# Identity products in TensorE's waits of a hybrid decoder step

**Profile.** One profiled execution on the slowest core, in us unless ns is written; L12 is line 12 of the kernel. 1 busy time (PEld: TensorE's weight loads), 2 busy tenths in 40 slices (PEclk: granted clock), 3 DMA queues, 4 the chain that ended last, 5 costly groups with the idle time before them and its releaser, 6 DMA issues. The chain is left out here.

```text
span 1865.1 us, 23110 instructions
## 1 busy us (share of the span) xinstructions
PE 1711.6 (92%) x8254; PEld 1260.1 (68%) x8254; DVE 1058.0 (57%) x2038; ACT 634.5 (34%) x1145; POOL 137.2 (7%) x238
## 2 busy tenths in 40 slices
PE   6799999999999999998588796899999999959998
PEld 1587877877787778774476695444545545858886
DVE  0377656864687558745258666665555542843332
ACT  3424445342634253324142362333333333121010
POOL 3111110000000000000232000000000001200000
PEclk9799999999999999999689755999999998559999
DMA  8537575454545464645473101101001001424331
GB/s 275 193 115 243 195 235 194 159 185 169 192 154 202 161 181 166 209 153 167 98 206 101 33 26 30 47 27 30 16 6 29 0 1 55 144 94 133 131 124 58
DMA packets 142832, 230.27 MB, mean 123 GB/s; under 512 B 14502, under 2 KB 95559, under 8 KB 142278
## 3 DMA queue, kind: packets, MB, share of 16 engines
q1 hardware_dynamic: 114627, 160.72, 27.2%
q0 software_dynamic: 16560, 54.86, 8.1%
q10 hardware_dynamic: 11531, 13.22, 2.3%
HBM read 175.01 MB, written 56.15 MB: 124 GB/s over the span
## 5 line engine op out<-in xcount | busy, mean ns | idle before, releaser
L662 PE MATMUL ps<-h_hi,w_hi 128*128 128x512 f32 x832 | 341.2, 410 | 0.0
L664 PE MATMUL ps<-h_lo,w_hi 128*128 128x512 f32 x832 | 326.5, 392 | 0.0
L663 PE MATMUL ps<-h_hi,w_lo 128*128 128x512 f32 x832 | 326.0, 392 | 0.0
L2282 PE MATMUL ps<-pT,values 128*65 128x512 f32 x412 | 210.8, 594 | 0.0
L2346 ACT ACTIVATE pT<-ps 128x512 f32<-128x512 f32 x206 | 123.0, 597 | 256.8 <-PE ps L2269 157.0
L2427 DVE TENSOR_REDUCE part_max<-ps 128x1 f32<-128x512 f32 (+3 forms) x211 | 140.7, 676 | 108.9 <-PE ps L2304 50.9
L1044 DVE SCALAR_TENSOR_TENSOR c_acc<-c_u,par,c_acc 128x512 f32<-128x512 f32 x240 | 180.2, 751 | 7.1
L663 PEld LDWEIGHTS ps<-h_hi,w_lo 128*128 128x128 f32 x832 | 157.4, 189 | 35.7 <-issue 5.7
L662 PEld LDWEIGHTS ps<-h_hi,w_hi 128*128 128x128 f32 x832 | 157.5, 189 | 35.6 <-issue 5.9
L664 PEld LDWEIGHTS ps<-h_lo,w_hi 128*128 128x128 f32 x832 | 157.1, 189 | 34.3
L2930 PE MATMUL ps<-w_out_hi,y_hi 128*128 128x512 f32 (+1 forms) x272 | 107.8, 396 | 10.6 <-DVE w_out_lo L2950 10.6
(11 more groups left out here) (624 smaller groups left out, 2968.1 us busy)
## 6 DMA issues: line engine op xcount, KB each, us to landing
w_hi<-split_weights SPq DMA_DIRECT2D x78, 512.0 KB, 3.7
w_lo<-split_weights SPq DMA_DIRECT2D x78, 512.0 KB, 4.6
w_raw<-in_w_in SPq DMA_DIRECT2D x26, 512.0 KB, 4.5
split_weights<-w_hi POOLq DMA_DIRECT2D x26, 512.0 KB, 5.5
split_weights<-w_lo POOLq DMA_DIRECT2D x26, 512.0 KB, 6.2
x_in<-in_x_prompt SPq DMA_DIRECT2D x4, 2048.0 KB, 10.6
tm<-in_x_prompt SPq DMA_DIRECT2D x16, 512.0 KB, 4.5
out_y_prompt<-y_out SPq DMA_DIRECT2D x16, 512.0 KB, 2.9
```

What stands on the lines that cost most here:

```text
L662: m.matmul(out, w_hi[:, b, kk, :], hh[:, kk, :], start=(kk == 0), stop=False)
L663: m.matmul(out, w_lo[:, b, kk, :], hh[:, kk, :], start=False, stop=False)
L664: return m.matmul(out, w_hi[:, b, kk, :], hl[:, kk, :], start=False, stop=(kk == KT - 1))
L2282: m.matmul(k.ps[0:VW, 5 + b, :], k.va[:, t, b, :], pT[:, i % NPT].rearrange("p h q -> p (h q)"), start=first, stop=end).then_inc(z["pv_don ...
```

**Old kernel.**

| what | value |
|---|---|
| time, median of 3 | 1869.05 us |
| the profiled execution | 1866.68 us, its span 1865.1 us |
| TensorE busy | 1711.6 us (92%) |
| VectorE busy | 1058.0 us (57%) |
| ScalarE busy | 634.5 us (34%) |
| mean granted clock of TensorE | 0.917 |

**Reference program.**

```python
kc, vc = compress_kv(rows[:, :, 0], rows[:, :, 1], lp)          # 127 compressed blocks
s_c = einsum('nqhd,ncd->nqhc', q, kc) * scale                   # choice
p_c = masked_softmax(s_c, cvalid); o_c = einsum('nqhc,ncd->nqhd', p_c, vc)
score = where(forced, inf, where(valid, block_importance(p_c.sum(axis=2), ns), -inf))
_, idx = lax.top_k(score, 16)                                   # 16 blocks of 64 rows
...                                                             # attention: chosen blocks (o_s), window of 512 (o_w)
return gates[..., 0:1] * o_c + gates[..., 1:2] * o_s + gates[..., 2:3] * o_w
...
out = jnp.concatenate([y_a, y_b, y_c, y_d], axis=-1) @ lp['w_out']
x = x + ada_gate[:, None] * out
```

**Change tried.** A helper issues n products of the 128x128 identity with itself, in f32, into a quarter of a PSUM bank that nothing reads. It is called at these places of TensorE's program:

```diff
+def warm(k, m, bank, n):
+    for _ in range(n):
+        m.matmul(k.ps[:, bank, 2 * P:3 * P], k.ident[:, :], k.ident[:, :], start=True, stop=True)
...
# choice
+            warm(k, m, 0, 14)
             for s in range(NC + 4):
                 for step, b in ((scores, s - 1), (turn, s - 3), (values, s - 4)):
                     if 0 <= b < NC:
                         step(b)
+                        warm(k, m, 0, 1)
+            warm(k, m, 0, 18)
             pe.wait_ge(z["chosen"], 1)
# attention
+            warm(k, m, 0, 24)
             pe.wait_ge(z["ready"], 4)
# sample attention
+            warm(k, m, 1, 8)
             for i, c in enumerate((128, 192, 256, 320)):
...
             last.then_inc(z["tr0"], 1)
+            warm(k, m, 1, 8)
             pe.wait_ge(z["gm"], 1)
...
+            warm(k, m, 1, 8)
             pe.wait_ge(z["q_in"], 1)
...
             last.then_inc(z["cs_"], 1)
+            warm(k, m, 1, 8)
             for half in range(2):
...
             pool_values(0, GW, lambda n, g: win[:, n, g, HD:P])
+            warm(k, m, 4, 26)
             pe.wait_ge(z["comb"], 1)
# output
+            warm(k, m, 7, 24)
             for t in range(NC + 1):
```

**After the run.** Slower: a run takes 1.3% more time than it did.

The changed kernel takes 1892.35 us (median of 4 runs, 1889.54 to 1897.45) against 1868.58 us: a ratio of 1.0133 (95% interval 1.0112 to 1.0155), slower by 24 us. The profiled execution took 1894.5 us with a span of 1892.9. The mean granted clock went up, from 0.917 to 0.923, and the kernel got slower all the same.

The account below looks back on a forecast made before the run. It took TensorE at half clock as the bound in choice and sample attention; 17 - 3 + 6 + 8 + 2 = 30 us off 1869, eased to 1843 us since not every stretch need hold the clock; range 1818 to 1885.

Parts of the forecast that it names:

- The step that failed: Choice: 14 products at the beginning bring the clock to 1.00 and the loop holds it; 17 us less over 16 blocks.
- first wait: Beginning of choice: the products there outlast this wait, which takes some 3 us off the loop's gain.
- The steady state: Choice's loop at full clock: TensorE's work 3.2 us a block, products included; VectorE's 3.67 us sets the pace, against 4.75.
- 17 - 3 = 14: Choice: 17 us gained over 16 blocks, less some 3 us for products that outlast the first wait.
- The way to the other side: Choice and sample attention: clock stays at half; 48 loop products cost 25 us, time near 1900 us; chance of slower 0.27.
- its smaller chance: Whole kernel: chance of slower 0.27, against faster 0.68 and same 0.05.
- The wait behind the loop: Choice's end: 18 products, 4.7 us at full clock, about fill a wait of 4.4 us.
- The other terms: Outside choice's loop: gains of 6 us in attention, 8 in sample attention and 2 in output.
- the full clock at attention's beginning: Attention: 24 products (6.2 us) about fill a wait of 7.4 us; attention begins at full clock, a gain of 6 us.
- 8 us net: Sample attention: 32 products in its beginning cost 8 to 17 us, most half-clock work is won back; 8 us gained net.
- a gain of 2 us: Output: an estimated gain of 2 us.

**Why the prediction was wrong.**

The forecast was 1843 us, 26 us faster; measured were 1892.35 us, 24 us slower. The main cause: the 48 identity products inside choice's loop ran at half clock, where TensorE is the limit, and lengthened a block from 4.75 to 6.14 us. Put into the kernel before alone, they cost 16.5 us (1886.38 against 1869.84); taken out of the change alone, they gave back 20 us (1872.25 against 1892.35, on two chips whose kernels before differ by 1.3 us). They ran at half clock because TensorE waits 2.51 us for the first normalised block while the pipeline fills, and the granted clock fell from 1.00 to 0.50 in that wait. With 14 more products in it, and nothing else altered, the clock stayed at 1.00 until the loop's last blocks and the kernel took 1856.96 us. Of the 23.8 us by which choice's transposes came later, 3.0 stood before the first scores, 16.2 came up in the loop, and 4.6 in the products behind it.

- **The step that failed** was "the 14 products at the beginning bring the clock to 1.00 and the loop holds it". The first half is right: the clock is 1.00 from 1060 to 1065 us. The second failed at the wait before the first transposes, which stood in the timeline of the kernel before too (2.03 us) and which the forecast doesn't name: its "first wait" is the one before the first scores, and its 3 us for that were right (3.0 measured). The forecast spoke of the loop in its steady state; the clock was lost while it filled.
- **The steady state was read rightly in the main.** Forecast were 3.2 us of TensorE's work and 3.67 us of VectorE's pace at full clock. With the wait filled and the clock at 1.00 a block took 3.29 us in the first half and 3.60 us in the second. The 3.67 us were read from a late block; in the first half VectorE's work was less (5.41 of 10 us busy in the kernel before, or 2.6 us a block), and TensorE was the limit. VectorE's choosing then came 15.6 us earlier than before (1124.08 against 1139.72), where 17 - 3 = 14 had been forecast.
- **The way to the other side had the right mechanism for choice's loop.** It said that the clock stays at half and the loop's 48 products cost 25 us, for about 1900 us. In the trace a block's three products cost 6.14 - 4.75 = 1.39 us, 0.46 each rather than 0.52, or 22 us for 48; the two runs that isolated them gave 16.5 and 20 us, since the products of the first and the last blocks lie in part in waits. It said nothing of a rise ahead of the loop. The prediction gives no reason for its smaller chance. The profile before did show TensorE busy for 10.00 of 10 us in every stretch from 1070 to 1130 us at a clock of 0.50; one product a step didn't change that.
- **The wait behind the loop had gone.** The 18 products there were to take 4.7 us at full clock and to fill a wait of 4.4 us. With the longer loop TensorE came to them only 2.1 us before VectorE's choosing ended, and ran most of them at half clock, so they put the transposes another 4.6 us behind.
- **The other terms were too high as well.** Some 16 us were forecast from attention, sample attention and output. Without the loop's products all the others together changed the time by a ratio of 1.0011 (1.0000 to 1.0023). In attention the gain of 0.8 us before the first scores was lost again. The clock, raised by the 18 products and at 1.00 through the 24, was back at 0.50 from 1176 us and came to 1.00 only in the stretch from 1200 us, 28 us after the first scores (1172.37); in the kernel before it was at 1.00 from 1176 us, 27 us after its first scores (1149.39). So the full clock at attention's beginning, put at 6 us, lasted less than 4 us of attention, which began 23.0 us late and ended 24.6 us late. In sample attention the clock was the step that failed as well, where 8 us net had been forecast: 32 products in front put the first keys 6.5 us later relative to attention's end (31.1 less 24.6), and the full clock, which lasted until about 1612 us, gave 5 back (26.0 by the first window keys); from there to 1650 us the clock was 0.51 with TensorE busy 37.47 of 38 us. In output, put at a gain of 2 us, the first products moved from 25.8 to 29.9 us late, since its 24 products took 8.05 us, and 2.1 of those 4.1 us came back later.

The Trainium skill, in "TensorE: Matmul & The Clock Gate", section "What's actually happening", says that "the default state is throttled, and activity releases the throttle". The trace agrees as far as it goes: 14 products back to back took the clock from 0.51 to 1.00. The table in that section of the Trainium skill names the fast state "Busy/warm"; this case's trace differs from that word, with TensorE busy 10.00 of 10 us at a clock of 0.50.

**What to carry to other kernels.**

Here 14 filler products back to back brought the clock to 1.00, but each product was paid in full where TensorE was the limit at half clock; so follow the granted clock stretch by stretch from the filler to the end of the loop it is meant for, and look first at the waits while the pipeline fills. One such wait, 2.51 us long, stood between a gain of 13 us (with it filled) and a loss of 24. A mean clock says little here: it rose from 0.917 to 0.923 while the kernel got slower.

**What was not expected of the hardware.**

- The loop ran at two lasting paces with the same instructions in a block: 6.14 us at a clock of 0.50 and 3.29 to 3.60 us at 1.00. With one product a step it kept, up to its last blocks, the pace with which it came out of the wait before the first transposes; with two, in the one run taken, it left the lower one by itself (0.81 from 1065 to 1070 us, 1.00 from 1080), and 48 products more made the kernel 30 us faster.
- The length of a wait alone didn't tell whether the clock fell. It outlived one of 1.84 us in the kernel with two products a step and one of 2.04 us before attention in the changed kernel; it fell in the one of 2.51 us, and behind one of 1.08 us at the loop's end with the wait before the first transposes filled.
- Without products in the loop but with the first wait filled, the same program took 1856 to 1859 us in four runs and 1868 to 1872 us in six; the mean clocks (0.939 or 0.940, and 0.929 or 0.930) suggest that the clock held in some runs and not in others. What decides it stays open. With the products it was 1856.2 to 1857.7 us in all four.
- One identity product in f32 shows as two records, and takes 0.22 us at a clock of 1.00 (24 of them in 1166.99 to 1172.37 us) and about 0.46 us as part of the loop at 0.50.
